# Two-layer decoder trunk: weight slots counted across layers, more places for cached keys, reordered start, score stage and last unit

## What was changed

1. Slots: `slot(L, u) = (u + L * N_UNITS) % 2`, with 97 units in a layer, in place of `u % 2`; the first unit of layer 1 lies in slot 1. The semaphore counts follow.
2. Keys: keys of samples 6 and 7 are loaded to places of their own (slots 6 and 7 of the area of `h`, free once the input projection is done), and keys 2 and 3 come ahead of them; value pages 0 and 1 follow in those places, pages of values 6 and 7 in places 0 and 1.
3. Beginning: sample rows are transposed second, ahead of the second chunk pair of the prompt; ScalarE copies chunk pairs 1 and 2 from PSUM, VectorE the others; squares come after all of `h_hi`. The loads of `shape_constants`, `mem_prompt` and `page_table` are issued behind the loop of the first projection, not in front of it.
4. Mixer: the transposes of key 1 stand ahead of the last input unit; the split of the first output unit is put around its result; the probabilities of heads 0 and 1 are transposed before the last sample's scores; the value tokens and the norm of the convolution are moved behind what they stood ahead of.
5. End: in the last unit all chunks of output 0 come first, then those of output 1, and each output is added, transposed, copied and stored by itself; ScalarE issues the last store of the sample rows.

```diff
-START_ORDER = (5, 0, 1, 4, 2, 3)
+START_ORDER = (5, 0, 4, 1, 2, 3)
-MIX_ORDER = (["state_in"] + ["win"] * 2 + ["q", "k"] + ["win", "win", "att_k", "win", "att_k"] + ["att_s"] * 2 + ["att_k"] * 6
+MIX_ORDER = (["state_in"] + ["win"] * 2 + ["q", "k"] + ["win", "win", "att_k", "att_k", "win"] + ["att_s"] * 2 + ["att_k"] * 6
...
+        def slot(L, u):
+            return (u + L * N_UNITS) % 2
...
-            if prev < 0:
+            if prev == -1:
                 return "turn", -1
+            if prev < -1:
+                return "unit", CKV_USED + 8 + 7 - USED
...
         def page_slot(n):
-            if n >= SAMPLES + 4:
+            if n in (6, 7):
+                return n
+            if SAMPLES <= n < SAMPLES + 2:
+                return 6 + n - SAMPLES
+            if SAMPLES + 4 <= n < SAMPLES + 6:
                 return n - SAMPLES
+            if SAMPLES + 6 <= n:
+                return n % 2
             return kv_slot(n)
...
-                if L == 0 and name == "f1in":
-                    sp.dma_start(const[:, P:], a["shape_constants"][:, P:]).then_inc(const_landed, 16)
-                    sp.dma_start(rows_in[:, 1, :, :], a["mem_prompt"].rearrange("o (c p) d -> p (o c) d", p=P)).then_inc(mem_landed, 16)
-                    sp.dma_start(pages[:, :], a["page_table"].rearrange("(o b) c -> o (b c)", o=1)).then_inc(pages_landed, 16)
                 with sp.Fori(1, KF // 2) as i:
                     for j in range(2):
                         load(L, i, UNITS[name] + j, v[L, i * 2 + j], gates=True)
+                if L == 0 and name == "f1in":
+                    sp.dma_start(rows_in[:, 1, :, :], a["mem_prompt"].rearrange("o (c p) d -> p (o c) d", p=P)).then_inc(mem_landed, 16)
+                    sp.dma_start(const[:, P:], a["shape_constants"][:, P:]).then_inc(const_landed, 16)
+                    sp.dma_start(pages[:, :], a["page_table"].rearrange("(o b) c -> o (b c)", o=1)).then_inc(pages_landed, 16)
...
-                cached_pages(L, (2,))
+                cached_pages(L, (2, 3))
                 load(L, 0, UNITS["wout"] + 2, by_cols[L, 2])
-                cached_pages(L, (3, 4, 12, 5, 13, 6, 14, 7, 15, 8, 9, 10, 11))
+                cached_pages(L, (6, 7, 4, 12, 5, 13, 14, 15, 8, 9, 10, 11))
...
+                    first_weights(0, first_half_landed, 32)
+                    act.wait_ge(start_taken, 3)
+                    rows_hi(L, 0, 0)
+                    first_rows(1)
+                    rows_hi(L, 0, 1)
+                    first_weights(1, raw_landed[0], raw_value(L, 0, 0))
+                    first_rows(2)
+                    rows_hi(L, 0, 2)
+                    act.wait_ge(start_taken, 4)
+                    rows_hi(L, 0, 3)
                     for m in range(4):
...
+                        rows_squared(m)
...
-                free(scaled(v_t[:, 2:4, :], win(8)[:, :, 0:T]))
+                split(L, 0, UNITS["wout"], (0,))
+                dve.wait_ge(acc_free, passed(L, 0, TURNS["att_k"][1]))
+                free(scaled(v_t[:, 2:4, :], acc(L, TURNS["win"][WIN_TURN[8]])[:, :, 0:T]))
+                split(L, 0, UNITS["wout"], (1,))
...
+            def last_rows(L):
+                pair = G[:, TURNS["f2out"][3] % 2, :, :]
+                for e in range(2):
+                    if e == 0:
+                        dve.wait_ge(last_summed, 1)
+                    else:
+                        dve.wait_ge(acc_ready, passed(L, 0, TURNS["f2out"][3]))
+                    stt(x[:, 6 + e, :], pair[:, e, 0:T], 0.5, x[:, 6 + e, :], ALU.mult, ALU.add).then_inc(last_added, 1)
+                for e in range(2):
+                    dve.wait_ge(final_turned, 4 + e)
+                    s = slice((6 + e) * P, (7 + e) * P)
+                    dve.tensor_copy(y_rows[:, 0:2, s], M[:, 2 + e, 0:2 * P].rearrange("p (c d) -> p c d", c=2)).then_inc(rows_ready, 1)
...
-                value_tokens(0)
                 dve.wait_ge(s_exp, L * 2 + 1)
                 dve.reciprocal(sm(7), sm(6))
                 dve.drain()
                 dve.tensor_scalar(sprobs[:, :], sprobs[:, :], sm(7), None, ALU.mult).then_inc(s_probs, 1)
+                value_tokens(0)
...
+            def last_unit(L, pair, nk, k0):
+                u = UNITS["f2out"] + 11
+                for m in range(2):
+                    for k in range(nk):
...
+                        mm(out, w_hi[:, slot(L, u), s], g_hi[:, k0 + k, :], False, False)
+                        mm(out, w_hi[:, slot(L, u), s], g_lo[:, k0 + k, :], False, False)
+                        ins = mm(out, w_lo[:, slot(L, u), s], g_hi[:, k0 + k, :], False, k == nk - 1)
+                    if m == 0:
+                        ins.then_inc(last_summed, 1)
+                ins.then_inc(acc_ready, 1)
+                for e in range(2):
+                    pe.wait_ge(last_added, e + 1)
...
+                    turn(M[0:TS, 1, e * P:(e + 1) * P], x[:, 6 + e, SEQ:T], P)
+                    for c in range(2):
+                        ins = turn(M[:, 2 + e, c * P:(c + 1) * P], x[:, 6 + e, c * P:(c + 1) * P])
+                    ins.then_inc(final_turned, 1)
...
+                att_turned(1)
                 win(8)
-                att_turned(1)
...
-                att_scores(SAMPLES - 1)
-                for j in range(2):
+                probs_turned(0)
+                att_scores(SAMPLES - 1)
+                probs_turned(1)
```

More of the change, by code:

```diff
@@ L106 @@
 N_UNITS = _u
-RING_UNITS = N_UNITS + N_UNITS % 2
 N_TURNS = _t
@@ L295, in trunk_kernel @@
         mem_landed, x_landed = sem("mem_landed"), sem("x_landed")
+        last_summed, last_added = sem("last_summed"), sem("last_added")
         x_first_landed, first_half_landed = sem("x_first_landed"), sem("first_half_landed")
@@ L405, in normalise_probs @@
                     dve.tensor_scalar(tile[:, h, s], tile[:, h, s], sm(48 + 2 * h + c), None, ALU.mult).then_inc(done, 1)
+        def slot(L, u):
+            return (u + L * N_UNITS) % 2
         def raw_value(L, i, u):
-            per_layer = RING_UNITS // 2 - (u % 2) * (RING_UNITS - N_UNITS)
-            return 32 * (L * per_layer + i + u // 2 + 1)
+            past = sum((N_UNITS + 1 - slot(l, slot(L, u))) // 2 for l in range(L))
+            return 32 * (past + i + u // 2 + 1)
         def half_value(L, i, u, half):
-            return L * (2 * RING_UNITS) + i * 4 + (2 * u + half + 1)
-        def half_inc(u, half):
-            return 1 + (2 * (RING_UNITS - N_UNITS) if (u == N_UNITS - 1 and half) else 0)
+            return L * (2 * N_UNITS) + i * 4 + (2 * u + half + 1)
         def turn_value(L, i, t):
@@ L459, in parts, with loaded, laid_out @@
             return [slice(half * n + k * ATT_W, half * n + (k + 1) * ATT_W) for k in range(2)]
-        def loaded(tile, u, s):
-            cols = tile[:, u % 2, s]
+        def loaded(tile, L, u, s):
+            cols = tile[:, slot(L, u), s]
             return cols.rearrange("p (h j r) -> p h j r", h=HEADS, j=QUADS) if by_quadrants(u) else cols
-        def laid_out(tile, u, s):
-            cols = tile[:, u % 2, s]
+        def laid_out(tile, L, u, s):
+            cols = tile[:, slot(L, u), s]
             return cols.rearrange("p (j h r) -> p h j r", h=HEADS, j=QUADS) if by_quadrants(u) else cols
@@ L584, in load @@
                 sp.sem_inc(sp_passed, 1)
-                dst = raw[:, u % 2, 0:nk * 256]
+                dst = raw[:, slot(L, u), 0:nk * 256]
                 if gates:
@@ L588, in load @@
                     for g in range(2):
-                        sp.dma_start(dst[:, :, g, :], src[:, :, g, :]).then_inc(raw_landed[u % 2], 16)
+                        sp.dma_start(dst[:, :, g, :], src[:, :, g, :]).then_inc(raw_landed[slot(L, u)], 16)
                 else:
-                    sp.dma_start(dst.rearrange("p (k c) -> p k c", c=c), src).then_inc(raw_landed[u % 2], 32)
+                    sp.dma_start(dst.rearrange("p (k c) -> p k c", c=c), src).then_inc(raw_landed[slot(L, u)], 32)
             def ffn_in(L, name, w):
@@ L634, in cached_pages @@
                         numbers = page_numbers(sp, of)
-                    if b < 2:
-                        sp.wait_ge(acc_ready, passed(L, 0, TURNS["att_k"][n - 2]))
-                    elif b < 4:
+                    if n in (6, 7, SAMPLES + 4, SAMPLES + 5):
+                        sp.wait_ge(acc_ready, passed(L, 0, TURNS["win"][WIN_TURN[8]]))
+                    elif n in (SAMPLES + 2, SAMPLES + 3):
                         sp.wait_ge(score_done, L * (2 * SAMPLES) + SAMPLES)
                     else:
-                        sp.wait_ge(acc_ready, passed(L, 0, TURNS["win"][WIN_TURN[8]]))
+                        last = {SAMPLES: 6, SAMPLES + 1: 7, SAMPLES + 6: 4, SAMPLES + 7: 5}.get(n, n - 2)
+                        sp.wait_ge(acc_ready, passed(L, 0, TURNS["att_k"][last]))
                     sp.sem_inc(sp_passed, 1)
@@ L663, in _, with prompt_rows @@
                 ffn_out(L, "f2out", a["w_ffn2_out"])
-            for m in range(4):
```

(107 more changed lines are left out.)

7 lines of the change are left out of this document (1 added, 6 removed).

## What the kernel has to compute

```python
def decoder_layer(x, pos0, pool_buf, conv_buf, past_k, past_v, mk, mv, p):
    x = x + 0.5 * swiglu_ffn(rms_norm(x, p['ln_ffn1']), p['w_ffn1_in'], p['w_ffn1_out'])
    y, new_pool, new_conv, k, v = mixer_groups(rms_norm(x, p['ln_mix']), pos0, pool_buf, conv_buf, past_k, past_v, p)
    x = x + y
    x = x + memory_attend(rms_norm(x, p['ln_cross']), mk, mv, p)
    x = x + 0.5 * swiglu_ffn(rms_norm(x, p['ln_ffn2']), p['w_ffn2_in'], p['w_ffn2_out'])
    return x, new_pool, new_conv, k, v

def swiglu_ffn(x, w_in, w_out):
    gate, up = jnp.split(x @ w_in, 2, axis=-1)
    return (jax.nn.silu(gate) * up) @ w_out
```

## Baseline

| | us |
|---|---|
| median of 3 runs | 1455.83 (1455.25 to 1459.59) |
| the profiled execution | 1453.77 |
| its span | 1452.1 |
| TensorE busy | 1417.9 (98%) |
| TensorE weight loads busy | 1338.5 (92%) |
| VectorE busy | 892.7 (61%) |
| ScalarE busy | 602.2 (41%) |

### One profiled run, no edit

One profiled execution on the slowest core, in us unless ns is written; L12 is line 12 of the kernel. 1 busy time (PEld: TensorE's weight loads), 2 busy tenths in 40 slices (PEclk: granted clock), 3 DMA queues, 4 the chain that ended last, 5 costly groups with the idle time before them and its releaser, 6 DMA issues. The chain is left out here.

```text
span 1452.1 us, 28305 instructions
## 1 busy us (share of the span) xinstructions
PE 1417.9 (98%) x11162; PEld 1338.5 (92%) x11162; DVE 892.7 (61%) x1248; ACT 602.2 (41%) x859; POOL 119.4 (8%) x173
## 2 busy tenths in 40 slices
PE   7999999989999999999999999999899999999998
PEld 7999999968977899999999999999698779999998
DVE  6666656746656566665466664576466565766643
ACT  5333434444543343333343333443545424533332
POOL 5000000331010120000000000024110110000000
PEclk9999999999999999999999999999999999999999
DMA  8766445665476766564456555554665776555553
GB/s 248 199 168 172 160 160 164 182 215 201 150 261 232 257 180 175 165 173 160 140 166 173 159 161 180 165 174 159 195 210 182 274 254 202 160 156 164 166 162 110
DMA packets 301726, 266.39 MB, mean 183 GB/s; under 512 B 8262, under 2 KB 269960, under 8 KB 301610
## 3 DMA queue, kind: packets, MB, share of 16 engines
q1 hardware_dynamic: 287426, 217.98, 49.6%
q0 software_dynamic: 14096, 47.18, 9.5%
q10 hardware_dynamic: 120, 0.04, 0.0%
HBM read 254.88 MB, written 8.56 MB: 181 GB/s over the span
## 5 line engine op out<-in xcount | busy, mean ns | idle before, releaser
L1053 DVE TENSOR_TENSOR w_lo<-raw_weights,w_hi 128x1024 fp32r<-128x1024 f32 (+2 forms) x404 | 452.9, 1164 | 143.7 <-ACT w_hi L783 142.8
L1561 PE MATMUL pairs<-h_hi,w_hi 128*128 128x288 f32 x1760 | 521.5, 296 | 7.2 <-DVE w_lo L1053 3.8
L1561 PE MATMUL pairs<-h_lo,w_hi 128*128 128x288 f32 x1760 | 522.5, 297 | 0.0
L1561 PE MATMUL pairs<-h_hi,w_lo 128*128 128x288 f32 x1760 | 520.4, 296 | 0.0
L783 ACT ACTIVATE w_hi<-raw_weights 128x1024 fp32r<-128x1024 f32 (+2 forms) x404 | 383.5, 999 | 282.8 <-PE pairs L1561 231.1
L1561 PEld LDWEIGHTS pairs<-h_hi,w_hi 128*128 128x128 f32 x1760 | 332.7, 189 | 11.4 <-DVE w_lo L1053 5.5
L1561 PEld LDWEIGHTS pairs<-h_lo,w_hi 128*128 128x128 f32 x1760 | 332.4, 189 | 0.5
L1561 PEld LDWEIGHTS pairs<-h_hi,w_lo 128*128 128x128 f32 x1760 | 332.3, 189 | 0.0
L1561 PE MATMUL pairs<-g_lo,w_hi 128*128 128x288 f32 x704 | 208.4, 296 | 0.0
L1561 PE MATMUL pairs<-g_hi,w_lo 128*128 128x288 f32 x704 | 207.6, 295 | 0.0
L1561 PE MATMUL pairs<-g_hi,w_hi 128*128 128x288 f32 x704 | 206.7, 294 | 0.0
(11 more groups left out here) (296 smaller groups left out, 1493.6 us busy)
## 6 DMA issues: line engine op xcount, KB each, us to landing
raw_weights<-in_w_ffn_in SPq DMA_DIRECT2D x174, 512.0 KB
raw_weights<-in_w_ffn_out SPq DMA_DIRECT2D x32, 1024.0 KB
raw_weights<-in_w_in SPq DMA_DIRECT2D x18, 1024.0 KB
mem_kv<-in_cache_mem_k POOLq DMA_DIRECT2D x16, 1024.0 KB, 5.3
raw_weights<-in_w_ckv SPq DMA_DIRECT2D x16, 1024.0 KB
raw_weights<-in_w_ffn_out SPq DMA_DIRECT2D x16, 768.0 KB
raw_weights<-in_w_out SPq DMA_DIRECT2D x8, 1024.0 KB
raw_weights<-in_w_cq SPq DMA_DIRECT2D x8, 1024.0 KB
```

The costliest lines, as they stand in the source:

```text
L1053: return dve.tensor_tensor(out, in0, in1, op)
L1561: return pe.matmul(out, lhsT, rhs, start=start, stop=stop, **kw)
```

## A guess before measuring

The prediction took TensorE, busy for 98% of the span, to bound the kernel. Its terms, 3.9 + 5.5 + 1.2 - 1.5 = 9.1 us off 1455.8, gave 1446.7 us, range 1441.5 to 1452.

## Timing with the edit

New time over old: 0.9889, so faster.

| | kernel before | changed kernel |
|---|---|---|
| median, us | 1455.54 (1450.65 to 1459.59, 4 runs) | 1437.50 (1437.13 to 1437.75, 4 runs) |
| span of the profiled execution, us | 1452.1 | 1436.0 |

The ratio is 0.9889, with a 95% interval of 0.9867 to 0.991. The forecast was 1446.7 us in a range of 1441.5 to 1452. The runs of the changed kernel also lie within 0.6 us, those of before over 9 us.

The account below looks back on a forecast made before the run.

Parts of the forecast that it names:

- the loads' term: First projection: the late 1 MB memory prompt load stands before the next projection's weights and may cost 1.5 us.
- Between the layers: From layer 0 to layer 1: the other slot removes TensorE's 2.5 us gap and the clock loss behind it, 3.9 us.
- The clock's part: Behind the gap between the layers: 13 matmuls missing at a low clock, less 0.3 us of gap, 1.4 us gained.
- The score stages: Both layers: own places for keys 6 and 7 and the new order remove about 5.5 of 8.1 us of waits.
- The end: Behind the last matmul: only halves of addition, transposes and copy remain, and one store fewer is queued, 1.2 us gained.
- The start: Before the first product: TensorE's transposes already fill most of the time and ScalarE gets two more copies; nothing counted.
- The prediction's way to end slower: Late loads hold up weights and constants, ScalarE stalls the second unit, pages gain little: 1457 us; chance of slower 0.03.

Follow-up runs that it names:

- runs 1: Changed kernel with constants, memory prompt and page table all loaded in front of the first projection's loop again: 1438.69 us, ratio to the kernel before 0.9913.
- 6: Changed kernel with the key pages in two shared places again, in the old order of loads: 1439.86 us, ratio to the kernel before 0.9901.
- 3: Changed kernel with constants and page table in front of the first projection's loop again, memory prompt behind it: 1438.03 us, ratio to the kernel before 0.9917.

## Afterwards

### Why the prediction was too small: a stall that the waits named by their last link

The forecast was a gain of 9.1 us; 18.0 were measured, and 14.7 to 15.8 against the later runs of the kernel before. The main cause of the missing gain is the place of three loads. The forecast held that loading the constants, the memory prompt and the page table behind the loop of the first projection would cost 1.5 us, since 1 MB would then stand in front of other weights; that was an estimate that no row of the trace had priced, and no run shows such a cost (1437.38 us with the memory prompt alone in front, 1437.50 with it behind). It gained: in the kernel before, this move alone took the time from 1453.29 to 1448.43 us, 4.9 us (ratio 0.9963, interval 0.9951 to 0.9975). The step was wrong in its sign and is off by 6.4 us.

What the step left out is what the page table sets free. GpSimd waits for it and then issues some thirty loads and copies within 19 us. In the kernel before they ran from 19 to 38 us, beside the first projection's weights: the DMA engines' share was 0.99, ScalarE waited 4.8 us for one unit of weights, TensorE 2.1 us for its `w_lo`, the granted clock fell, and 48 products ran in 10 us where 78 do otherwise. Behind the loop the same burst runs from 146 to 165 us, and TensorE does not wait. The length of the first projection tells the same in every trace: with the burst beside it 146.8 us in the kernel before, and 145.3 and 144.4 in the changed kernel with all three loads, or constants and page table, back in front; with the burst behind it 143.0 to 143.4 us in five kernels. Which of the loads matters was told apart in part: with the memory prompt alone back in front of the loop the kernel took 1437.38 us with 78 products in the stretch from 40 to 50 us; with the constants and the page table back in front and the prompt behind, 67 products, and runs of 1436.89 to 1442.17 us. Which of GpSimd's loads does the harm was not tested.

The profile of before held a sign of it: of TensorE's waits 3.8 us were put down to `w_lo`, 2.1 of them in one piece. That wait names VectorE, as the last link; its chain leads over ScalarE to the weights' DMA, and the prediction didn't follow it. The page's DMA row, busy tenths of slices of some 36 us, shows the burst only beside the other kernels: it starts with 8 and 7 in the kernel before, with 9 and 7 and with 8 and 7 in the changed kernel with all three loads, or constants and page table, in front, and with 6 or 7 and then 6 in the five kernels with the burst behind the loop.

The traces show the burst and the late weights together: from 20 to 80 us ScalarE waits 6.3 us for weights in the kernel before, 6.2 with all three loads back in front, 5.9 with constants and page table in front, and not at all in the five kernels with the burst behind the loop. How GpSimd's loads delay the weights is shown by no run.

The stall's size isn't fixed. Put back in the changed kernel, the three loads cost 1.2 us in the median (1438.69 us, runs of 1436.40 to 1444.32), in the kernel before 4.9. In the two profiled executions TensorE's waits from 20 to 80 us sum to about the same (2.3 and 2.4 us). But the former waited 1.6 us at the longest and kept a granted clock of 1.00, the latter 2.1 us and fell to 0.66 from 45 to 50 us: 60 against 48 products from 40 to 50 us, which is the 1.5 us between their first projections. Why the wait falls into shorter pieces is open: that the changed start gives the weights the lead (the next ones are issued at 15.8 us, with the three loads put back, and not at 17.3) is only argued, as the new order of the start was not run by itself.

Without the loads' term the forecast summed to 10.6 us. From the kernel before with the loads moved (1448.43 us) to the changed kernel (1437.50) it is 10.9, though the two were not timed side by side; from the kernel before (1452.16) to the changed kernel with the loads put back (1438.69) it is 13.5. That 10.6 lies so near to 10.9 is in part luck, as one term was too large and parts that the forecast didn't have made up for it. Step by step:

- Between the layers, forecast 3.9 us. The gap of 2.5 us is gone, and the first unit of layer 1 is 1.6 us shorter in the traces, 4.1 in all against the profiled execution. But with the slots alone counted as before the median rose by 2.2 us only (1439.61 against 1437.38 us). The clock's part, forecast as 1.4 us, is worked out from the earlier trace rows: 4 us by 31 products give 0.13 us for each, 13 are missing, and of the first 4 us TensorE is idle for 0.3. It shows in the trace of the execution of 1441.14 us; the three others, at 1439.3 to 1439.8, leave no room for it. The term was taken from one trace as if it always came.
- The score stages, forecast 5.5 us, gave 1.9 and 2.9 us in the two layers' traces. The waits for key pages fell from 4.8 to 3.0 us; those for ScalarE (1.9) and the 1.4 us that the forecast put down to VectorE behind the tokens are gone. The latter was the drain behind the pooling result; the tokens' own drain now costs 1.9 us where it cost 0.6. With the keys in the two shared places again TensorE waited 5.4 us ahead of the key transposes in place of 3.0 and the kernel took 1439.86 us, so the places may be half of the gain; the times don't show it, and the new order wasn't run by itself.
- The end, forecast 1.2 us, gave 1.3: half of the addition, of the transposes and of the copy stand behind the last product.
- The start, forecast as nothing, gave 0.6 us up to the first product. In the kernel before TensorE's transposes do fill what comes ahead of it once they have begun: 5.2 of the 5.65 us from 7.7 to 13.35. The first product also moves by about as much between executions (11.7 to 12.8 us in those of the changed start), so little is to be read from this.

One more part was in no step. Between layer 0's score stage and layer 1 the span is 4.4 us shorter, of which the gap is 2.5. From 522 to 534 us GpSimd issues its loads for the next layer in the kernel before, and behind them ScalarE waits 3.0 us for weights and TensorE 1.2 us for `w_lo`: the same chain as in the first projection. The three kernels with the old places of keys show waits of ScalarE of 3.0, 2.4 and 3.3 us there and of TensorE of 1.2, 0.6 and 1.4; the five with the new ones 1.3 to 1.8 and 0.2. Why the places should matter stays open: no experiment changed this by itself, and one profile of each kernel may be chance.

The gain of 18.0 us is itself not firm: beside the runs of the experiments the kernel before took 1452.16 and 1453.29 us in place of 1455.54, which leaves 14.7 to 15.8. The runs of the kernel before spread over 7 to 9 us in each set.

### What to carry to other kernels

A load that only carries a table can gate another engine's whole queue (here GpSimd waited 16.1 us for it, with some thirty issues behind); before moving it, list what waits for its semaphore and when that traffic will run. Follow a wait of the busiest engine past the engine that it names (here VectorE, then ScalarE, then the weights' DMA), above all where one long wait stands among thousands of products without any. Where runs of a kernel spread over several us, look for such a stall and for the clock behind it: its cost in one profile is not its cost in the median.

### What the runs showed of the hardware

The same gap of TensorE, 2.51 us in front of layer 1's first product, was followed by a granted clock of 0.64 over 4 us in the kernel before, 0.69 with the slots undone in the changed kernel, and 1.00 in the kernel before with the loads moved. The first unit of layer 1 took 7.97, 7.96 and 6.43 us there. So this gap cost its own 2.51 us, and in two of the three traces 1.5 us more. A wait of 2.1 us near 43 us was followed by 0.66 from 45 to 50 us in the kernel before; behind waits of 1.6, 1.4 and 1.2 us in three other traces (runs 1, 6 and 3) the row stayed at 1.00. The prediction's way to end slower has each drop of the clock double the loss: with the drop the stretch from 40 to 50 us lost some 3.9 us to a wait of 2.1 us, 1.8 times as much, and layer 1's beginning 4.0 us to a gap of 2.51, 1.6 times. Where the row shows 0.50 (736 to 738 us in the kernel before), a product starts every 0.24 us; where it shows 1.00 (15 to 17 us), every 0.13. The first products of all are as slow although the row shows 1.00 (13.7 to 14.7 us in the kernel before, one each 0.24 us), so there their pace tells more than the row.

```profile
45.00:50.00 5.00, 5.00 (x28) 5.00 (x27) 3.08 (x6) 2.27 (x3) 0.00 (x0) 0.66 0.91 259
736.00:738.00 2.00, 2.00 (x10) 2.00 (x9) 1.36 (x3) 1.98 (x4) 0.00 (x0) 0.50 0.58 163
```

The runs point to a low clock behind the gap that comes in some executions of one and the same kernel only: with the slots undone three took 1439.34 to 1439.75 us, and a fourth 1441.14, whose profile shows 0.69.
